# Modulation sums cut in four, and one adaLN unit moved from the key round to the mixer's tail

## The diff under test

The sums of `mods` become four calls of four columns each. In an FFN they stand in and behind the last up product and around the first two of the last down products, all ahead of the last down products of tile 0; in the mixer one stands behind each `w_o` product of tile 0. In the block-1 mixers the adaLN unit of position 17 of the key round (unit 5 of the next sublayer) goes to the tail's n = 0, and each later unit two positions on, the last to n = 12. The loads follow in SyncE's order: the tail's adaLN loads stand behind the loads of units 6, 8, 10, 12 and of `w_o` parts 0 and 2, where they stood behind those of units 2, 4, ... 12.

```diff
-MIX_ADA = (1, 3, 5, 6, 8, 10, 11, 13, 15, 17)
+MIX_ADA = (1, 3, 5, 6, 8, 10, 11, 13, 15)
...
# SyncE, tail
-                    if ada and 2 <= n <= 12 and n % 2 == 0:
-                        load_ada((ada, 5 + n // 2))
+                    if ada and n >= 6 and n % 2 == 0:
+                        load_ada((ada, 3 + n // 2))
                 for j in range(4):
                     load(BASE[s] + at + len(units) + j, wo[:, 2 * j:2 * j + 2, :])
+                    if ada and j % 2 == 0:
+                        load_ada((ada, 10 + j // 2))
...
# SyncE, mixer
-                    if n + 12 in MIX_ADA[:-1]:
+                    if n + 12 in MIX_ADA:
                         load_ada(mix_ada(s)[MIX_ADA.index(n + 12) + 1])
...
# VectorE, tail
-                    if ada_ is not None and n <= 10 and n % 2 == 0:
-                        ada((ada_, 6 + n // 2))
+                    if ada_ is not None and n % 2 == 0:
+                        ada((ada_, 5 + n // 2))
...
# TensorE
-            def mods(p):
-                pe.wait_ge(ada_used, ada_no(p, 7) + 1)
-                for c in range(16):
+            def mods(p, part):
+
+                if part == 0:
+                    pe.wait_ge(ada_used, ada_no(p, 7) + 1)
+                for c in range(4 * part, 4 * part + 4):
                     i = MM(MOD[:, c:c + 1], acc[:, c * P:(c + 1) * P], ones[:, 0:1], start=True, stop=True)
-                i.then_inc(mod_done, 1)
+                if part == 3:
+                    i.then_inc(mod_done, 1)
...
# TensorE, FFN
-                    up(i, 1, 1)
+                    if i == NG - 1 and s < 5:
+                        def first_mods():
+                            pe.wait_ge(hL_done, (fo * NG + i - 1) * 2 + 2)
+                            mods(s + 1, 0)
+                        up(i, 1, 1, None, first_mods)
+                        mods(s + 1, 1)
+                    else:
+                        up(i, 1, 1)
...
                 down(i - 1, 0, 0)
+                if s < 5:
+                    mods(s + 1, 2)
                 turn_h(i, 0)
                 down(i - 1, 0, 1)
+                if s < 5:
+                    mods(s + 1, 3)
                 down(i, 0, 0)
                 down(i, 0, 1)
                 turn_h(i, 1)
                 down(i - 1, 1, 0)
                 down(i - 1, 1, 1)
                 if s < 5:
-                    mods(s + 1)
                     turn_x(s + 1, 0)
...
# TensorE, output product of the mixer
                 for j in range(4):
                     part(j, 0)
+                    if s < 5:
+                        mods(s + 1, j)
                 pe.wait_ge(m32_done, n0 + 4)
                 for j in range(3):
                     part(j, 1)
-                if s < 5:
-                    mods(s + 1)
                 turn_x(s + 1, 0)
```

## The computation

```python
cs = jax.nn.silu(c)
for l in range(DEPTH):
    mod = (cs @ ada_w[l] + ada_b[l]).reshape(B, N_SUB, 3, D_MODEL)[:, :, :, None, :]
    h = _rmsnorm(x, norm_g[l, 0]) * (1.0 + mod[:, 0, 1]) + mod[:, 0, 0]
    x = x + 0.5 * mod[:, 0, 2] * _swiglu(h, ...)
    h = _rmsnorm(x, norm_g[l, 1]) * (1.0 + mod[:, 1, 1]) + mod[:, 1, 0]
    x = x + mod[:, 1, 2] * _mixer(h, ...)
    h = _rmsnorm(x, norm_g[l, 2]) * (1.0 + mod[:, 2, 1]) + mod[:, 2, 0]
    x = x + 0.5 * mod[:, 2, 2] * _swiglu(h, ...)
return _rmsnorm(x, final_g)
```

## Baseline

| What | Value |
|---|---|
| Median of 3 runs | 2225.42 us (2220.58 to 2226.83) |
| Profiled execution, its own time | 2226.43 us |
| Profiled execution, span of the trace | 2224.1 us |
| Granted TensorE clock, mean | 0.973 of full |
| TensorE busy | 2114.3 us, 95% |
| VectorE busy | 1437.5 us, 65% |
| ScalarE busy | 1008.6 us, 45% |
| DMA, mean | 197 GB/s |
| Chain that ended last | TensorE 79%, VectorE 10%, ScalarE 6% |
| TensorE's wait for `negm` of VectorE (first scores of a mixer) | 6.6 us in 2 waits, the longest 3.3 us |
| Sums of `mods` (L1535) in the chain, five places | 3.46, 4.00, 4.09, 4.21, 3.46 us |
| VectorE's idle time until `mods` (L1535) had ended | 6.7 us in 5 waits |

### Profiler output for the unedited kernel

The page is one execution under the profiler, slowest core; times in us unless marked ns, Lnnn a source line. Parts: engine busy times, 40 slices in busy tenths (PEclk is TensorE's granted clock), DMA queues, the critical chain, the costliest instruction groups (busy, mean ns, idle before and its releaser), DMA issues.

```text
span 2224.1 us, 29825 instructions
## 1 busy us (share of the span) xinstructions
PE 2114.3 (95%) x12031; PEld 1845.0 (83%) x12031; DVE 1437.5 (65%) x1893; ACT 1008.6 (45%) x1249; POOL 31.4 (1%) x57
## 2 busy tenths in 40 slices
PE   6999999999999999999999999998999877899998
PEld 5788898999788888889899988886887866897887
DVE  5777676668676677767666865446445467556544
ACT  3443544444544454354444444445444466536443
POOL 0000000000000000000000000000000000000000
PEclk9999999999999999999999999999999888999999
DMA  9687687547587758758754756554654422454652
GB/s 299 230 288 245 199 275 215 133 150 265 179 274 252 232 183 270 238 175 287 250 136 133 248 202 208 189 185 145 201 189 151 152 76 67 133 183 167 205 186 82
DMA packets 355916, 438.09 MB, mean 197 GB/s; under 512 B 9563, under 2 KB 323355, under 8 KB 355780
## 3 DMA queue, kind: packets, MB, share of 16 engines
q1 hardware_dynamic: 350592, 420.51, 58.1%
q0 software_dynamic: 4160, 14.23, 2.9%
q10 hardware_dynamic: 1028, 1.45, 0.2%
HBM read 435.05 MB, written 1.11 MB: 196 GB/s over the span
## 4 chain that ended last, share of the span: by engine, by line
PE 79%; DVE 10%; ACT 6%; issue 2%; DVEq 2%; DMA 1%; SPq 0%; ACTq 0%
PE PC L1494 6%; PE PC L1495 6%; PE PC L1496 6%; PE PA L1494 6%; PE PA L1496 6%; PE PA L1495 6%; PE PB L1494 5%; PE PB L1496 5%; PE PB L1495 5%; PE PA L1487 5%; PE PA L1488 4%; PE PA L1489 4%; DVE lo L968 3%; PE PC L1487 2%; PE PC L1489 2%; PE PC L1488 2%
## 5 line engine op out<-in xcount | busy, mean ns | idle before, releaser
L968 DVE TENSOR_TENSOR lo<-raw,hi 128x2048 fp32r<-128x2048 f32 x277 | 633.5, 2290 | 277.3 <-ACT hi L608 276.8
L608 ACT ACTIVATE hi<-raw 128x2048 fp32r<-128x2048 f32 x277 | 528.8, 1910 | 248.1 <-PE PC L1496 143.2
L1487 PE MATMUL PA<-nl,hi 128*128 128x256 f32 x976 | 291.0, 298 | 5.5 <-DVE lo L968 5.5
L1488 PE MATMUL PA<-nh,lo 128*128 128x256 f32 x976 | 283.5, 290 | 0.0
L1489 PE MATMUL PA<-nh,hi 128*128 128x256 f32 x976 | 283.0, 290 | 0.0
L979 DVE SCALAR_TENSOR_TENSOR acc<-raw,cs,acc 128x256 f32<-128x256 f32 x469 | 227.3, 485 | 36.7 <-issue 1.8
L1494 PE MATMUL PA<-hi,nl 128*128 128x512 f32 (+1 forms) x528 | 211.8, 401 | 17.1 <-DVE nl L1047 17.1
L1496 PE MATMUL PA<-hi,nh 128*128 128x512 f32 (+1 forms) x528 | 207.8, 394 | 0.0
L1495 PE MATMUL PA<-lo,nh 128*128 128x512 f32 (+1 forms) x528 | 207.4, 393 | 0.0
L1487 PEld LDWEIGHTS PA<-nl,hi 128*128 128x128 f32 x976 | 195.7, 201 | 7.6 <-DVE lo L968 5.9
L1488 PEld LDWEIGHTS PA<-nh,lo 128*128 128x128 f32 x976 | 195.3, 200 | 0.7 <-issue 0.5
(11 more groups left out here) (278 smaller groups left out, 3862.7 us busy)
## 6 DMA issues: line engine op xcount, KB each, us to landing
raw<-in_w_in SPq DMA_DIRECT2D x90, 1024.0 KB, 5.9
raw<-in_ada_w SPq DMA_DIRECT2D x70, 1024.0 KB, 7.4
raw<-in_ffn_w_gate SPq DMA_DIRECT2D x88, 512.0 KB, 4.1
raw<-in_ffn_w_up SPq DMA_DIRECT2D x88, 512.0 KB, 5.2
raw<-in_ffn_w_down SPq DMA_DIRECT2D x44, 1024.0 KB, 5.0
raw<-in_ffn_w SPq DMA_DIRECT2D x88, 512.0 KB, 4.8
raw<-in_ffn_w SPq DMA_DIRECT2D x22, 1024.0 KB, 4.8
raw<-in_w_o SPq DMA_DIRECT2D x12, 1024.0 KB, 5.2
```

The costliest lines, as they stand in the source:

```text
L608: A(parts_of(n)[0], raw[:, n % 3, :], ACT.Copy).then_inc(hi_done, 1)
L968: V.tensor_tensor(l, raw[:, n % 3, :], h.bitcast(F32), ALU.subtract).then_inc(lo_done, 1)
L1487: MM(o, wh[:, c0:c0 + w], xl, start=first, stop=False, skip_group_check=True)
L1488: MM(o, wl[:, c0:c0 + w], xh, start=False, stop=False, skip_group_check=True)
```

## Measured

The edit cost 2.7% of the run time.

The kernel takes 2283.34 us (median of 4 runs, 2280.73 to 2286.52), 1.027 times the time before, with an interval of 1.0252 to 1.0289: 2.7% slower (the two medians alone, 2283.34 and 2225.42 us, give 1.026). The profiled execution itself took 2284.48 us, its span is 2282.2 us.

What follows compares the result with a forecast made beforehand. In the mixers' tails, with VectorE and TensorE almost level, late adaLN loads through one staging buffer were to set the pace. Terms: 50 - 6.6 - 6 + 4.6 = 42 us slower, so 2266 us, range 2234 to 2284 us.

Steps and rivals of the forecast that it cites:

- The loop of the tail: Mixers' tail: load, unit, products and splits take 14 to 18 us a pair, not 12.8; 50 us lost over two tails.
- the load of 6.9 us: Mixers' tail: an adaLN load issued at 500.46 us was waited for until 507.35 us, 6.9 us in each loop turn.
- Taking the last adaLN unit out of the key round: Key rounds: VectorE reaches first scores 4.2 us earlier, TensorE's 3.3 us wait falls away, twice: 6.6 us won.
- Cutting the sums: Two mixer ends: sums cut in four between dense products keep the clock up; with earlier sums, 3 us won at each.
- At the three FFN ends: Sums delay tile 0's last products by 3.7 us and VectorE's norm chain nearly as much; 4.6 us lost in all.
- The way to the other side: Mixers' tail: loads land in the slack after all, kernel ends near 2213 us; faster by over 0.3% given 0.14.

## Afterwards

### Why the prediction was right in its direction and cause, and short in its size

The forecast was 2266 us, 2234 to 2284; the kernel takes 2283.34 us, at the very edge, and 1.027 times 2225.42 us would be 2285.5 us, beyond it. Slower was given 78 chances in 100, and slower it is. The forecast added up to 42 us, and the kernel lost 57.9 us.

The main cause of the outcome is that in the tail of a mixer (its last fourteen weight units and those of `w_o`) the loads of the adaLN matrix are issued one pair of weight units later than before. With that alone done to the kernel before, it took 2281.92 us against 2222.05 us, 1.0269 times; with that alone undone in the changed kernel, it took 2223.59 us, 1.000 times. VectorE makes the weight splits (the low parts of the weights) in one order with the adaLN sums. It waits 31.8 us for six loads in the first tail, where it waited 1.3 us, and TensorE then waits 24.6 us there for the splits.

By the starts of the same VectorE instructions in the profiles before and after, the two tails lose 69.3 us, the key rounds (attention, ahead of the tails) win 12.9, the mixer ends win 4.7, the three FFN ends lose 5.7, and stretches in which nothing was changed differ by 0.6: 58.0 us in all. Two terms were mis-sized, with opposite signs: the tails by 19 us, the key rounds by 6.

Point by point:

- The loop of the tail (load, adaLN sum, products and splits, next load, with one staging buffer) was forecast at 14 to 18 us for a pair of units and 50 us for both tails. The loop is there, but its size was off: in the first tail the pairs take 14.4 to 20.1 us, and the tails cost 33.3 + 36.0 = 69.3 us. The term that failed is the load of 6.9 us. It was read from a load that stood ahead of weight units in SyncE's order. In the changed kernel each stands right behind a weight unit of 1 MB, and the six in the first tail took 7.5 to 9.1 us from issue to use, 8.0 us in the mean; the six in the second took 7.6 to 9.1, 8.2 us in the mean. In the first tail the six loads are 6.5 us longer together than forecast: the split forecast to end near 585 us, 26 us later than before, ended at 592.6 us, 33.8 us later. The rest of the loop came out nearly as forecast (4.3 us for a unit, 2.2 to 6.7 us for products and splits). What makes the second tail 2.7 us worse than the first was not taken apart.
- Taking the last adaLN unit out of the key round was forecast to save TensorE's wait of 3.3 us for the first scores, twice. It saved 6.6 and 6.3 us. The step missed what the wait had cost behind it: before, the clock was at its lower level for the next 6 us, and now it stays up (rows below). TensorE's starts in the first key round show the two halves: it runs 6.3 us later than before ahead of the wait, 3.0 us later at the product behind it, and 0.1 us earlier from 372 us on, where the clock of the kernel before is back up.
- Cutting the sums was forecast to keep the clock up and to win 3 us at each mixer end. The clock does stay at 1.00 there, and the ends won 3.0 and 1.7 us. The second had less to win: before, the clock was 0.61 in the mean from 1320 to 1324 us and 0.96 from 1324 to 1328 us, which is a loss of some 1.7 us (an estimate from these two windows), where the first end had it lowered from 583 to 590 us.
- At the three FFN ends the forecast was a loss of 4.6 us, as the sums now stand ahead of the last products that VectorE's norm chain waits for. It came to 3.1 and, for the other two together, 2.6 us. With the sums cut in four and nothing moved the kernel took 1.0025 times as long (1.0015 to 1.0035).
- The way to the other side, that the loads land in the tail's slack, did not come about: at the first of the late loads the slack was 1.9 us from the issue to VectorE's readiness (494.30 to 496.15 us), against a load of 7.9 us.

Windows of the kernel before at the first scores of the first mixer (the third column from the right is the clock):

```profile
362.00:364.00 2.00, 0.00 (x0) 0.00 (x0) 1.77 (x4) 0.00 (x0) 0.00 (x0) 1.00 1.09 383
364.00:366.00 2.00, 0.74 (x2) 0.65 (x3) 1.13 (x3) 0.71 (x2) 0.00 (x0) 0.79 0.15 47
366.00:368.00 2.00, 2.00 (x6) 1.18 (x4) 0.00 (x0) 0.00 (x0) 0.00 (x0) 0.50 0.00 0
368.00:370.00 2.00, 2.00 (x10) 1.89 (x10) 1.71 (x2) 0.50 (x1) 0.00 (x0) 0.50 0.00 0
370.00:372.00 2.00, 2.00 (x12) 2.00 (x10) 0.20 (x1) 1.76 (x4) 0.75 (x1) 0.51 0.05 8
```

Windows after at the same work, whose first scores reach VectorE 2.2 us later:

```profile
366.00:368.00 2.00, 2.00 (x19) 2.00 (x18) 1.29 (x3) 0.60 (x2) 0.00 (x0) 1.00 0.35 83
368.00:370.00 2.00, 2.00 (x12) 1.42 (x11) 0.17 (x1) 0.11 (x2) 0.00 (x0) 1.00 1.06 374
370.00:372.00 2.00, 2.00 (x19) 2.00 (x18) 1.74 (x2) 0.64 (x2) 0.00 (x0) 1.00 0.36 116
```

The product behind the wait, before and then after, takes 2.93 us at the lower level and 1.56 us at the upper one:

```profile
365.25 2.93 PE L1635 MATMUL PC<-k,q 64*128 64x256 f32 x6 [3.29 <-DVE negm L1177]
```

```profile
368.23 1.56 PE L1650 MATMUL PC<-k,q 64*128 64x256 f32 x6
```

TensorE is idle from 362 us before; the clock falls near the end of the wait of 3.3 us and stays at 0.50 until about 372 us, so that some 6 us of work run at half speed. The Trainium skill, "TensorE: Matmul & The Clock Gate", Part 1, says that the gate has two settings only, full and half rate. The trace agrees: 1.00 and 0.50, and the values between are means over a stretch in which it changed.

### What to carry to other kernels

When work is moved on an engine, move the load that feeds it by as much, and check on the issuing queue how far ahead of its use each load is issued: with one staging buffer, a load issued too late puts its whole length into every turn of the loop. Read that length from a load that stands where the new one will stand, behind what it will queue behind. And price a removed wait of TensorE with the clock that it takes down, not with its idle time alone.

### What the hardware showed that was not expected

An adaLN load of 1 MB took a median of 5.3 us to land where it was issued ahead of the weight units (the changed kernel with its loads put back, six loads from 480 to 545 us), and 7.8 us where it was issued right behind one (the changed kernel, six loads from 488 to 590 us). The Trainium skill, "DMA: Bandwidth & Descriptors", section "Queues, rings and completion order", says that on each DMA engine the descriptors of one queue are consumed in ring order. The trace agrees in the order: in the changed kernel each of the six landed 2.9 to 4.3 us after the weight unit that was issued 0.4 us ahead of it.

A wait of TensorE of 3.3 us cost about as much again behind it, at the lower clock: the key rounds won 6.6 and 6.3 us when it was gone.
